# Two stacked blocks on one core: all expert products from split parts, with the state parked meanwhile

### What is the reference?

```python
D_MODEL, SEQ, N_EXPERTS, D_EXPERT, TOP_K_EXPERT = 1024, 1024, 16, 256, 2

def hierarchical_moe(x, w_group, b_group, w_router, b_router, w_gate, w_up, w_down):
    ...
    combine = jnp.sum(jax.nn.one_hot(expert_id, N_EXPERTS, dtype=jnp.float32) * e_weight[..., None], axis=1)
    gate = jnp.einsum('nd,edf->nef', xf, w_gate)
    up = jnp.einsum('nd,edf->nef', xf, w_up)
    act = jax.nn.silu(gate) * up * combine[:, :, None].astype(x.dtype)
    out = jnp.einsum('nef,efd->nd', act, w_down)
    return out.reshape(B, S, D).astype(x.dtype)

def first_block(x, ...):
    ...
        h = h + jnp.concatenate([y_dil, y_na], axis=-1) @ w_out[layer]
        h = h + hierarchical_moe(rms_norm(h, norm_ffn_g[layer]), ...)
    return rms_norm(h, norm_final_g)

def reference(x, ...):
    x = first_block(x, ...)
    return second_block(x, ...)
```

### What was edited?

All four gate/up pages of an expert are split by GpSimd. The down pages are split anew for every block: ScalarE writes the rounded parts of both pages, VectorE the remainders, and the activations of the block are split too (VectorE). TensorE then computes every product of a block as three matmuls. The larger buffer of rounded expert parts lies over the state hT, so the state is stored to DRAM ahead of the experts and loaded back, half behind the gates of the third-last expert and half behind those of the one after it. The token rows to scatter lie in other buffers, and the loads of the next stage wait for the last down product instead of the last gate product.

```diff
-KSPLIT = 6
+KPAGES = 4
...
-            third.enter_context(nc.sbuf_tensor("experts_skip", [P, 21 * S], f32r))
+            XHIGH = third.enter_context(nc.sbuf_tensor("experts_hi", [P, XBUF * KPAGES * S], f32r))
+            third.enter_context(nc.sbuf_tensor("experts_skip", [P, (21 - XBUF * KPAGES) * S], f32r))
             XLOW = third.enter_context(nc.sbuf_tensor("experts_lo", [P, 18 * S], f32r))
-            XHIGH = third.enter_context(nc.sbuf_tensor("experts_hi", [P, 9 * S], f32r))
...
+                    if e == 0:
+                        sp.wait_ge(h_ready, NT)
+                        sp.dma_start(h_keep, hT[:]).then_inc(parked, 16)
+                for i, e in enumerate((N_EXP - 3, N_EXP - 2)):
+                    used = sp.value_load(R("ends_i")[0:1, e:e + 1].bitcast(i32), min_val=1, max_val=NBLK + 1)
+                    sp.wait_ge(gates_done, used)
+                    sp.dma_start(hT[:, 4 * i:4 * i + 4, :], h_keep[:, 4 * i:4 * i + 4, :]).then_inc(parked, 16)
...
                 if u == U_IN2:
                     experts()
-                    sp.wait_ge(mm_done, done(use_g[NBLK - 1]))
+                    sp.wait_ge(mm_done, done(use_y[NBLK - 1]))
...
-                for p in range(KSPLIT // 2):
-                    at_lo, at_hi = ((e % XBUF) * XPG + p) * S, ((e + 2) % XBUF * 3 + p) * S
+                for p in range(KPAGES):
+                    at_lo, at_hi = ((e % XBUF) * XPG + p) * S, ((e + 2) % XBUF * KPAGES + p) * S
                     hi, w = XHIGH[:, at_hi:at_hi + S], xw[:, at_lo:at_lo + S]
                     pool.tensor_copy(hi, w).then_inc(expert_hi, 1)
-                    pool.wait_ge(expert_hi, KSPLIT // 2 * e + p + 1)
-                    if p == KSPLIT // 2 - 1:
+                    pool.wait_ge(expert_hi, KPAGES * e + p + 1)
+                    if p == KPAGES - 1:
                         pool.wait_ge(expert_down[e % XBUF], 16 * (e // XBUF + 1))
                     lo = pool.tensor_tensor(XLOW[:, at_lo:at_lo + S], w, hi.bitcast(f32), ALU.subtract)
...
             pool.wait_ge(x_scattered, 16 * 2 * NT)
+            pool.wait_ge(parked, PARKED + 16)
+            pool.wait_ge(hg_ready, NT)
...
-                for k in range(KSPLIT):
+                for k in range(NT):
...
-                    pe.matmul(ps[:, 0:HALF], xhi, wlo, start=False, stop=False)
-                for k in range(KSPLIT, NT):
-                    mm = pe.matmul(ps[:, 0:HALF], XTAIL[b % 2][:, (k - KSPLIT) * P:(k - KSPLIT + 1) * P],
-                                   xw[:, bass.ds(pages[b] + k * HALF, HALF)], start=False, stop=(k == NT - 1))
+                    mm = pe.matmul(ps[:, 0:HALF], xhi, wlo, start=False, stop=(k == NT - 1))
...
-                for half in range(2):
-                    for f in range(2):
-                        mm = pe.matmul(ps[:, half * HALF:(half + 1) * HALF], HAT[b % 2][:, f * P:(f + 1) * P],
-                                       xw[:, bass.ds(pages[b] + 4 * S + f * S + half * HALF, HALF)], start=(f == 0), stop=(f == 1))
+                for f in range(2):
+                    pe.wait_ge(xlo_ready, down_lo0 + 2 * b + f + 1)
+                    ahi, alo = HAHI[b % 2][:, f * P:(f + 1) * P], HALO[b % 2][:, f * P:(f + 1) * P]
+                    for half in range(2):
+                        c = slice(half * HALF, (half + 1) * HALF)
+                        pe.matmul(ps[:, c], alo, DHI[f][:, c], start=(f == 0), stop=False)
+                        pe.matmul(ps[:, c], ahi, DHI[f][:, c], start=False, stop=False)
+                        mm = pe.matmul(ps[:, c], ahi, DLO[f][:, c], start=False, stop=(f == 1))
...
-                act.activation(XTAIL[b % 2], PS[bank(use_x[b])][:, KSPLIT * P:S], ACT.Copy)
-                act.activation(XTHI[b % 2][:, 0:KSPLIT * P], PS[bank(use_x[b])][:, 0:KSPLIT * P], ACT.Copy).then_inc(xT_ready, 1)
+                act.activation(XTHI[b % 2], PS[bank(use_x[b])][:, :], ACT.Copy).then_inc(xT_ready, 1)
...
+            def block_down_hi(b):
+                page = act.value_load(R("page_i")[0:1, b:b + 1].bitcast(i32), min_val=0, max_val=2 * XPG * S)
+                if b >= 1:
+                    act.wait_ge(mm_done, done(use_y[b - 1]))
+                for f in range(2):
+                    act.activation(DHI[f], xw[:, bass.ds(page + (4 + f) * S, S)], ACT.Copy).then_inc(xhi_ready, 1)
...
-                for lag, stage in ((0, block_xT), (1, block_silu), (3, block_store)):
+                for lag, stage in ((0, block_xT), (1, block_silu), (3, block_store), (1, block_down_hi)):
...
-                dve.tensor_copy(HAT[b % 2], PS[bank(use_h[b])][:, 0:F_EXP]).then_inc(hT_ready, 1)
+                link(dve.tensor_copy(HAHI[b % 2], PS[bank(use_h[b])][:, 0:F_EXP]))
+                dve.tensor_tensor(HALO[b % 2], PS[bank(use_h[b])][:, 0:F_EXP], HAHI[b % 2].bitcast(f32), ALU.subtract).then_inc(hT_ready, 1)
+
+            def block_down_lo(b):
+                page = dve.value_load(R("page_i")[0:1, b:b + 1].bitcast(i32), min_val=0, max_val=2 * XPG * S)
+                for f in range(2):
+                    dve.wait_ge(xhi_ready, down_lo0 + 2 * b + f + 1)
+                    dve.tensor_tensor(DLO[f], xw[:, bass.ds(page + (4 + f) * S, S)], DHI[f].bitcast(f32), ALU.subtract).then_inc(xlo_ready, 1)
...
-                for lag, stage in ((0, block_xlo), (1, block_up), (2, block_y), (1, block_hT)):
+                for lag, stage in ((0, block_xlo), (1, block_up), (2, block_y), (1, block_hT), (1, block_down_lo)):
...
             def ysum_to_h(t):
+                if t == 0:
+                    dve.wait_ge(parked, PARKED + 48)
```

More of the change, by code:

```diff
@@ L408, in build @@
         P_BOTH = take(1)
+        down_lo0 = split_base[0]
+        split_base[0] += 2 * NBLK
         hn_lo0 = split_base[0]
@@ L583, in R @@
             return routing[:, a:a + n]
+        XTM = [Wp[4], Wp[5], Wp[6], Wp[7]] + [ring[:, i, :] for i in range(RING)]
         XB = [Wp[10], Wp[11]]
         XTHI, XTLO = [Wr[12][:, :], Wr[7][:, :]], [Wr[4][:, :], Wr[40][:, :]]
[L588 to L592, removed]
+        SG = [Bp[2][:, 0:F_EXP], Bp[2][:, F_EXP:2 * F_EXP]]
+        HA = [Bp[2][:, 2 * F_EXP:3 * F_EXP], Bp[2][:, 3 * F_EXP:4 * F_EXP]]
+        HAHI = [Wr[32][:, 0:F_EXP], Wr[32][:, F_EXP:2 * F_EXP]]
+        HALO = [Wr[32][:, 2 * F_EXP:3 * F_EXP], Wr[32][:, 3 * F_EXP:4 * F_EXP]]
+        YB = [Bp[4], Bp[5], Bp[6]]
+        DHI, DLO = [Wr[36][:, :], Wr[37][:, :]], [Wr[38][:, :], Wr[39][:, :]]
         LOGIT = Wp[22][0:20, :]
@@ L875, in _ @@
                     pool.indirect_dma_start(x_slots, bass.IndirectOffsetOnAxis(ap=R(name)[:, tt:tt + 1].bitcast(u32), axis=0),
-                                            Wp[tt], None, bounds_check=NBLK * P - 1, oob_is_err=True).then_inc(x_scattered, 16)
+                                            XTM[tt], None, bounds_check=NBLK * P - 1, oob_is_err=True).then_inc(x_scattered, 16)
             pool.wait_ge(x_scattered, 16 * 2 * NT)
+            pool.wait_ge(parked, PARKED + 16)
+            pool.wait_ge(hg_ready, NT)
             for e in range(1, N_EXP):
@@ L1230, in block_g @@
                 pages[b] = pe.value_load(R("page_i")[0:1, b:b + 1].bitcast(i32), min_val=0, max_val=2 * XPG * S)
-                his[b] = pe.value_load(R("hi_i")[0:1, b:b + 1].bitcast(i32), min_val=0, max_val=6 * S)
+                his[b] = pe.value_load(R("hi_i")[0:1, b:b + 1].bitcast(i32), min_val=0, max_val=2 * KPAGES * S)
                 pe.wait_ge(expert_split, pe.value_load(R("wait_i")[0:1, b:b + 1].bitcast(i32), min_val=1, max_val=N_EXP))
@@ L1689, in _ @@
                 act.wait_ge(mm_done, done(P_XTM + tt))
-                act.activation(Wp[tt], PS[bank(P_XTM + tt)][:, :], ACT.Copy,
+                act.activation(XTM[tt], PS[bank(P_XTM + tt)][:, :], ACT.Copy,
                                scale=std[:, n_ffn["index"] % 4, tt:tt + 1]).then_inc(xtm_ready, 1)
@@ L1719, in block_store @@
                 act.dma_start(y_slots[b * P:(b + 1) * P, :], YB[b % 3]).then_inc(y_stored[b % 3], 16)
+            def block_down_hi(b):
[4 more added lines that the diff above has]
+                    act.activation(DHI[f], xw[:, bass.ds(page + (4 + f) * S, S)], ACT.Copy).then_inc(xhi_ready, 1)
+            act.wait_ge(routed, 3)
             for t in range(NBLK + 3):
-                for lag, stage in ((0, block_xT), (1, block_silu), (3, block_store)):
+                for lag, stage in ((0, block_xT), (1, block_silu), (3, block_store), (1, block_down_hi)):
                     if 0 <= t - lag < NBLK:
@@ L2377, in _ @@
             tt_(R("cmp")[:, 0:NBLK], R("cmp")[:, 0:NBLK], R("fq"), ALU.add)
-            ts(R("cmp")[:, 0:NBLK], R("cmp")[:, 0:NBLK], -1.0, float(3 * S), ALU.add, ALU.mult)
+            ts(R("cmp")[:, 0:NBLK], R("cmp")[:, 0:NBLK], -1.0, float(KPAGES * S), ALU.add, ALU.mult)
             link(dve.tensor_copy(R("hi_i").bitcast(i32), R("cmp")[:, 0:NBLK]))
@@ L2397, in block_xlo @@
             def block_xlo(b):
-                c = slice(0, KSPLIT * P)
```

(9 more changed lines are left out.)

### Where does the old version spend its time?

The page is one execution under the profiler, slowest core; times in us unless marked ns, Lnnn a source line. Parts: engine busy times, 40 slices in busy tenths (PEclk is TensorE's granted clock), DMA queues, the critical chain, the costliest instruction groups (busy, mean ns, idle before and its releaser), DMA issues.

```text
span 2323.7 us, 26206 instructions
## 1 busy us (share of the span) xinstructions
PE 2158.1 (93%) x10096; PEld 1692.4 (73%) x10096; DVE 1130.5 (49%) x1787; ACT 531.2 (23%) x900; POOL 945.7 (41%) x579
## 2 busy tenths in 40 slices
PE   6999999988967999995998997999999999999997
PEld 5888889987835666653765566688888888888875
DVE  7998335664131222225888776744331332233135
ACT  4110057666221111112310034212110110011011
POOL 3553346751736567003038821243323323323324
PEclk9999999999987999997999998999999999999998
DMA  5553165654466787227222211211111111111113
GB/s 218 210 216 126 45 167 156 179 168 145 159 255 239 293 311 293 105 105 274 91 91 83 99 55 39 89 55 46 46 41 59 46 46 46 55 50 41 56 29 116
DMA packets 79104, 286.93 MB, mean 123 GB/s; under 512 B 24152, under 2 KB 24408, under 8 KB 71320
## 3 DMA queue, kind: packets, MB, share of 16 engines
q1 hardware_dynamic: 43720, 185.17, 23.1%
q10 hardware_dynamic: 27712, 61.48, 7.6%
q0 software_dynamic: 7552, 38.60, 4.6%
HBM read 212.28 MB, written 80.81 MB: 126 GB/s over the span
## 4 chain that ended last, share of the span: by engine, by line
PE 63%; DVE 9%; issue 3%; POOL 3%; ACT 2%; DMA 2%; DVEq 0%; SPq 0%; ACTq 0%; POOLq 0%
PE ps L1004 12%; PE ps L1006 12%; PE ps L1008 12%; PE ps L1258 4%; PE ps L1242 2%; PE ps L1238 2%; PE ps L1240 2%; PE ps L1239 2%; PE ps L1162 1%; PE ps L1226 1%; PE ps L986 1%; PE ps L989 1%; PE ps L988 1%; PE ps L1102 1%; PE ps L1365 1%
## 5 line engine op out<-in xcount | busy, mean ns | idle before, releaser
L1004 PE MATMUL ps<-work_part 128*128 128x512 f32 x1760 | 548.8, 393 | 9.9 <-POOL work_part L777 7.4
L1008 PE MATMUL ps<-work_part 128*128 128x512 f32 x1760 | 543.2, 390 | 0.0
L773 POOL CAST work_part<-ring 128x1024 fp32r<-128x1024 f32 (+2 forms) x124 | 121.9, 983 | 739.2 <-PE ps L1008 614.3
L1004 PEld LDWEIGHTS ps<-work_part 128*128 128x128 f32 x1760 | 330.6, 188 | 84.3 <-POOL work_part L777 7.5
L1008 PEld LDWEIGHTS ps<-work_part 128*128 128x128 f32 x1760 | 331.3, 188 | 69.2
L1006 PE MATMUL ps<-work_part 128*128 128x512 f32 x1152 | 354.7, 389 | 0.0
L777 POOL TENSOR_TENSOR work_part<-ring,work_part 128x1024 fp32r<-128x1024 f32 (+2 forms) x124 | 284.1, 2291 | 15.9 <-PE ps L1456 6.1
L1006 PEld LDWEIGHTS ps<-work_part 128*128 128x128 f32 x1152 | 216.3, 188 | 44.9
L1006 PE MATMUL ps<-hT_part,work_part 128*128 128x512 f32 x608 | 188.8, 392 | 0.0
L2283 DVE TENSOR_TENSOR hT<-ps,hT 128x1024 f32<-128x1024 f32 x40 | 49.0, 1225 | 261.5 <-PE ps L1008 245.0
L1006 PEld LDWEIGHTS ps<-hT_part,work_part 128*128 128x128 f32 x608 | 115.0, 189 | 24.3
(11 more groups left out here) (398 smaller groups left out, 3378.5 us busy)
## 6 DMA issues: line engine op xcount, KB each, us to landing
pages<-w_moe SPq DMA_DIRECT2D x16, 2048.0 KB, 9.9
ring<-w_up_units SPq DMA_DIRECT2D x44, 512.0 KB, 3.4
w_parts<-work_part SPq DMA_DIRECT2D x36, 512.0 KB, 3.6
work_part<-w_parts SPq DMA_DIRECT2D x36, 512.0 KB, 4.1
pages<-w_moe SPq DMA_DIRECT2D x16, 1024.0 KB, 6.7
x_slots<-zeros ACTq DMA_DIRECT2D x31, 512.0 KB, 4.0
work<-x_slots ACTq DMA_DIRECT2D x31, 512.0 KB, 5.8
y_slots<-work ACTq DMA_DIRECT2D x31, 512.0 KB, 2.7
```

Source lines behind the costliest of these rows:

```text
L773: pool.tensor_copy(WHI[n % 2][:, 0:cols], w).then_inc(whi_ready, 1)
L1004: pe.matmul(ps[:, c], whi[:, w], hi[k][:, c], start=(k == 0), stop=False)
L1008: mm = pe.matmul(ps[:, c], wlo[:, w], hi[k][:, c], start=False, stop=(k == len(hi) - 1))
```

### How long did it take before?

| | |
|---|---|
| time, median of 3 runs | 2330.38 us (2324.33 to 2336.33) |
| span of the profiled execution | 2323.7 us |
| TensorE busy | 2158.1 us (93%) |
| VectorE busy | 1130.5 us (49%) |
| ScalarE busy | 531.2 us (23%) |
| GpSimd busy | 945.7 us (41%) |
| TensorE busy, 800 to 900 us | 97.55 us |
| TensorE busy, 900 to 1000 us | 100.00 us |
| DMA, 800 to 900 us | 0.86 of the engines' time, 325 GB/s |
| DMA, 900 to 1000 us | 0.37, 138 GB/s |

### What did the forecast say?

TensorE was taken to bound the expert stretch. Gains of 14 us while GpSimd splits and 10 us behind, less 2 us for state moves and later loads, gave 22 us: 2308 us, range 2294 to 2327.

### What happened to the run time?

Change in run time: +0.7%.

The changed kernel takes 2345.13 us (median of five runs, 2341.88 to 2346.87) against 2330.38 us before. The ratio is 1.007, with a 95% interval of 1.0054 to 1.0086: slower by 0.7%, where 1.0% faster was forecast. The profiled executions span 2345.1 us after and 2323.7 us before; the one before is among the quicker of its runs, so the spans differ by more than the medians.

What follows compares the result with a forecast made beforehand.

Steps and rivals of the forecast that it cites:

- Plain fp32 products turned into three matmuls of split parts, 1.0 us less per block: Expert blocks on TensorE: six plain products become triples, 0.858 to 0.69 us each, so a block falls from 10.36 to 9.35 us.
- GpSimd at 3.4 us per page, 13.6 us per expert, done at about 920 us: GpSimd's gate/up splits: four pages cost 13.6 us per expert instead of 10.2; 15 experts finish about 920 us, with some pauses.
- 14 + 10 us won over the stretch: Expert blocks: 14 of 21 us won in about 21 blocks while GpSimd splits, the full 10 us in ten blocks behind.
- VectorE and ScalarE have idle time for the down pages, so they cost nothing: Down pages, each block: two VectorE passes of 1.22 us, ScalarE about as much, both fitting idle time in 9.35 us.
- The rival: passes of VectorE and GpSimd slow each other, down pages come late, 1.5 us more per block, 2370 us: Expert blocks: mutual slowing and late down splits add 1.5 us per block instead of taking 1.0; 2370 us; slower given 0.07.
- 1 us for storing the state ahead of the experts and loading it back: Around the experts: the parked state moves while the path waits for other things; 1 us taken off the gain.
- 1 us for the later loads behind the last block: Behind the last expert block: the next stage's later loads take 1 us off the gain.

### Why was the prediction wrong?

The kernel became 0.7% slower because VectorE's new passes over the down pages and GpSimd's splits of the gate/up pages block each other. A page of GpSimd grew from 3.4 to 4.07 us, GpSimd became the pace of the expert blocks, and TensorE waited 25.7 us for split pages. The number that shows it: with the same VectorE passes reading one operand from PSUM, the stretch of the blocks (from the start of the first gate product to the end of the last gate/up product) fell from 329.5 to 307.8 us and the kernel took 2326.87 us instead of 2345.13. Before the change the stretch was 323.2 us. The blocking agrees with the Trainium skill, "GPSIMD Engine Reference", section "Specifications", which has GpSimd's SBUF interfaces shared with VectorE and in contention with VectorE instructions that have two SBUF inputs. "SBUF — State Buffer", section "SBUF: two separate sides", in the Trainium skill, calls it an exclusive lock and not a split of bandwidth. The sums here fit that: what VectorE lost (40 us over 40 passes) and what GpSimd lost (39 us over 60 pages) come in steps of about 1 us, and of the 61 GpSimd operations between 712 and 956 us that overlapped none of these passes not one was longer than before.

The mutual blocking costs some 20 us of the stretch, more than the cheaper products give back. The last block and a late store behind it cost another 7.6 us, and the routing ahead of the scatter 2.6 us.

Point by point:

- **Plain fp32 products turned into three matmuls of split parts, 1.0 us less per block.** Right in kind, somewhat too large. In the quiet end of the stretch a block took 9.54 us against 10.36 before, so 0.82 us, or 25 us for 30 blocks.
- **GpSimd at 3.4 us per page, 13.6 us per expert, done at about 920 us.** This is the step that failed. The duration was taken from a trace in which each VectorE pass beside the splits had an operand in PSUM. The change put passes with two SBUF operands there. GpSimd took 4.07 us per page and was done at 956 us. From the first block's first gate product to the last block's first one it took 323.8 us, 37.6 us more than 30 undisturbed blocks of 9.54 us; with the remainders left out it was 18.6 us more, and with the PSUM operand 15.8 us.
- **14 + 10 us won over the stretch.** Too large even without the collision. With the remainders left out the stretch was 12.7 us shorter than before, and with the PSUM operand 15.4 us, not 24: at 3.4 us per page TensorE still waited 10 to 11 us for splits. The trace of the kernel with the PSUM operand shows where. Between 855 and 885 us three blocks in a row each waited for the next expert. GpSimd split without a pause from 857 us on, and the last two of these blocks started 13.76 us apart, the time of four pages, and not 9.54. The forecast counted GpSimd's work against all blocks together and not expert by expert.
- **VectorE and ScalarE have idle time for the down pages, so they cost nothing.** Counting idle time of the two engines was right for TensorE's down products: with three gate/up pages and split down products TensorE waited 3.6 us for remainders, once, and the stretch was 7.6 us shorter than before. It missed that VectorE's idle time is no use where its work takes GpSimd's. The 1.22 us of a VectorE pass came from a pass with two SBUF operands at 1101.7 us, beside which GpSimd did nothing; beside the splits the mean was 2.23 us.
- **The rival: passes of VectorE and GpSimd slow each other, down pages come late, 1.5 us more per block, 2370 us.** It named the mutual slowing, but put the harm in the wrong place, and a slower kernel was given a chance of 0.07. The harm came by the gate/up splits, and the stretch grew by 6.3 us over 30 blocks, 0.21 us each.
- **1 us for storing the state ahead of the experts and loading it back.** Not seen as a cost of its own: GpSimd's first split behind the scatter waited for the scatter's DMA, 4.3 us, as before (4.5). But the fourth page of the first expert made the routing ahead of the scatter 2.6 us longer, again by the collision. From the first split to the scatter it took 24.0 us before and 23.8 us with three pages, and 26.5 or 26.6 us in every kernel with four.
- **1 us for the later loads behind the last block.** Too small: the gather began 5.6 us later after the last down product. Another 2.0 us, in no term of the forecast, were lost in the last block itself, where TensorE waited 3.6 us for a down page's remainder. Four loads of 512 KB were issued 1.4 us ahead of the last store of rows, which then took 8.2 us. With the store put first the gather began 5.6 us earlier, and some 3 us of that remained at the store of the state.

The sums of the parts against the kernel before (routing, stretch, from the stretch to the gather): for the changed kernel 2.6 + 6.3 + 7.6 = 16.5 us, measured 14.8 between the medians; with the remainders left out 2.6 - 12.7 + 5.8 = -4.3 us, measured 0.19% less, or 4.4 us. With the PSUM operand the sum is 2.6 - 15.4 + 8.3 = -4.5 us and the measured 0.03% less, under 1 us; with four pages and plain down products it is 2.5 - 6.8 + 5.4 = 1.1 us and the measured 0.19% more, 4.4 us. The missing 3 to 4 us fit what the profiled executions of these two kernels show behind the store of the state, in a part that the change does not touch: they took 7 us longer there than the kernel before, and from 1280 to 1320 us the granted clock was 0.91 and not 1.00. Why it fell there stays open.

### What carries over to other kernels?

Before work is moved onto an idle VectorE, look at which memory its operands are in and what GpSimd does at that time: a pass with two SBUF operands beside GpSimd's SBUF work costs both engines, and here each collision cost about 1 us on either side, while the same pass with one PSUM operand cost nothing. A duration in the trace holds only for the neighbours it had there. Two halves of a change that each shorten a stretch can lengthen it together (7.6 and 6.8 us off apart, 6.3 us on together), so time them apart before adding their gains up.

### What did the runs show of the hardware that was not expected?

- GpSimd's rounding has one input and still waits: 1.04 us alone, 2.04 us beside a VectorE pass with two SBUF operands. Its remainder went from 2.35 to 3.26 us.
- A small operation can wait for the whole of a large one. A VectorE operation on 128x32 elements took 2.06 us instead of 0.19 when GpSimd was in the remainder of a page, about the 2.36 us of that whole operation.
- Four loads of 512 KB issued 1.4 us ahead of a 512 KB store made it last 8.2 us, where the median such store took 2.7 us.
